# Hybrid decoder step: persistent spare weight slots for odd expert blocks, and a last down pass from spare slots into another PSUM bank

**Profile.** One profiled execution on the slowest core, in us unless ns is written; L12 is line 12 of the kernel. 1 busy time (PEld: TensorE's weight loads), 2 busy tenths in 40 slices (PEclk: granted clock), 3 DMA queues, 4 the chain that ended last, 5 costly groups with the idle time before them and its releaser, 6 DMA issues.

```text
span 1293.6 us, 19123 instructions
## 1 busy us (share of the span) xinstructions
PE 1231.8 (95%) x7387; PEld 554.9 (43%) x7387; DVE 512.0 (40%) x1055; ACT 241.8 (19%) x411; POOL 68.5 (5%) x149
## 2 busy tenths in 40 slices
PE   7999989989999999999999999999999999999995
PEld 5887757655433333333333333333333333333321
DVE  1184776254554333333333333333333333333344
ACT  3223611321611111111111111111111111111103
POOL 3002102001310000000000000000000000000000
PEclk9999999999999999999999999999999999999999
DMA  9343307419699999999999999999999999999994
GB/s 304 132 142 130 130 7 210 173 54 352 265 377 398 430 429 429 427 429 428 429 429 430 429 427 427 430 429 429 430 428 428 426 430 430 428 429 428 426 386 164
DMA packets 62436, 450.56 MB, mean 348 GB/s; under 512 B 9410, under 2 KB 18744, under 8 KB 36056
## 3 DMA queue, kind: packets, MB, share of 16 engines
q1 hardware_dynamic: 57332, 446.17, 83.7%
q10 hardware_dynamic: 5068, 3.89, 1.2%
HBM read 443.88 MB, written 6.26 MB: 348 GB/s over the span
## 4 chain that ended last, share of the span: by engine, by line
DMA 40%; PE 26%; DVE 3%; issue 2%; ACT 0%; SPq 0%; DVEq 0%; ACTq 0%
DMA ring<-in_w_gu 37%; PE ps L1059 17%; PE ps L1086 5%; DMA ring<-in_w_down 2%; PE ps L999 2%; PE ps L1022 1%; DVE x_tok L1840 1%; PE ps L1038 1%; DVE proj L1815 1%; DVE proj L1809 1%; PE ps L1046 0%; DVE x_tok L1906 0%; PE ps L1013 0%; DVE proj L1814 0%; SPq L390 0%
## 5 line engine op out<-in xcount | busy, mean ns | idle before, releaser
L1059 PE MATMUL ps<-ring,proj 128*64 128x512 f32 x2024 | 459.0, 595 | 19.8 <-DMA ring<-in_w_gu 19.6
L1059 PEld LDWEIGHTS ps<-ring,proj 128*64 128x64 f32 x2024 | 139.2, 136 | 256.8 <-issue 218.4
L1086 PE MATMUL ps<-ring,proj 128*64 128x512 f32 x1024 | 245.7, 602 | 1.9 <-DMA ring<-in_w_down 1.9
L1840 DVE TENSOR_TENSOR x_tok<-x_tok,ps 96x512 f32<-96x512 f32 x192 | 122.6, 679 | 84.0 <-PE ps L1022 79.5
L1808 DVE TENSOR_SCALAR proj<-ps 128x512 f32<-128x512 f32 x32 | 22.1, 691 | 302.1 <-PE ps L1059 301.2
L1086 PEld LDWEIGHTS ps<-ring,proj 128*64 128x64 f32 x1024 | 63.9, 136 | 115.9 <-issue 105.3
L1350 ACT ACTIVATE proj<-ps,wide 128x512 f32<-128x512 f32 x32 | 22.0, 687 | 435.5 <-DVE wide L1823 423.2
L650 PE MATMUL ps<-feat,ring 128*128 128x280 f32 x384 | 97.0, 404 | 0.0
L618 PE MATMUL ps<-feat,ring 128*128 128x280 f32 x384 | 93.5, 406 | 0.2 <-DVEq L1415 0.2
L618 PEld LDWEIGHTS ps<-feat,ring 128*128 128x128 f32 x384 | 74.1, 194 | 19.1 <-DVE feat L1414 0.5
L650 PEld LDWEIGHTS ps<-feat,ring 128*128 128x128 f32 x384 | 71.2, 191 | 19.6 <-issue 3.3
(11 more groups left out here) (379 smaller groups left out, 1010.7 us busy)
## 6 DMA issues: line engine op xcount, KB each, us to landing
ring<-in_w_gu SPq DMA_DIRECT2D x116, 2048.0 KB, 25.0
ring<-in_w_down SPq DMA_DIRECT2D x63, 2048.0 KB, 23.4
ring<-in_w_in SPq DMA_DIRECT2D x11, 2048.0 KB, 8.9
ring<-in_w_gu SPq DMA_DIRECT2D x21, 1024.0 KB, 8.9
ring<-in_w_in SPq DMA_DIRECT2D x2, 1024.0 KB, 8.8
out<-states SPq DMA_DIRECT2D x1, 2048.0 KB, 8.7
ring<-in_w_oa SPq DMA_DIRECT2D x1, 2048.0 KB, 9.0
ring<-in_w_ob SPq DMA_DIRECT2D x1, 2048.0 KB, 11.7
```

The source lines that it names most:

```text
L1059: last = mm(bank(j // 2)[64 * (j % 2):64 * (j % 2) + 64, :], xgT[:, k % 4, k // 4, :], w[:, 512 * j:512 * j + 512], start=False, stop=k == ...
L1086: last = mm(bank(4)[64 * j:64 * j + 64, :], h[:, k % 4, 64 * (k // 4):64 * (k // 4) + 64], ring[:, KT + k // 2, n:n + 512], start=False, s ...
L1840: tt(x, x, bank(banks[i][j])[0:TP, :], ALU.add).then_inc(sg["comb_taken"], 1)
```

**Old kernel.**

| what | value |
|---|---|
| time, median of 3 runs | 1296.76 us (1295.3 to 1298.88) |
| the profiled execution | 1295.45 us, span 1293.6 us, granted TensorE clock 0.998 |
| TensorE matmul busy | 1231.8 us (95%) |
| chain that ended last | DMA 40%, PE 26% |
| w_gu loads of 2048 KB | 116, median 25.0 us from issue to landing |
| w_gu loads of 1024 KB into the ring | 21, median 8.9 us |
| w_down loads of 2048 KB | 63, median 23.4 us |

**Reference program.**

```python
def expert_block(args):
    xb, e = args
    gu = xb @ w_gu[e] + b_gu[e]                  # 1024 x 2048, float32
    gate, up = gu[:, :D_FF], gu[:, D_FF:]
    gate = jnp.minimum(gate, SWIGLU_LIMIT)
    up = jnp.clip(up, -SWIGLU_LIMIT, SWIGLU_LIMIT)
    hmid = (up + 1.0) * gate * jax.nn.sigmoid(SWIGLU_ALPHA * gate)
    return hmid @ w_down[e] + b_down[e]          # 1024 x 1024, float32
...
y = jnp.zeros((T + 1, D), f32).at[row_tok].add(y_rows.astype(f32) * row_gate[:, None])
```

**Modification.** Two spare pairs of slots (4 MiB) lie in `states` and `proj`; the small tiles that lay there move to `feat` and to other parts of `proj`. Odd blocks up to 29 take their first four gate/up slots from the spare pairs, even blocks from the ring, so these loads are issued two blocks ahead, and the loops of SyncE and TensorE take two blocks a turn. The first spare pair of block 1 is loaded as soon as the merged rows are there. The last block's down weights go into the spare pairs, without a wait; its down pass sums in bank 2 and adds back after k = 3, 4 and 5. The broadcast load of `norm_final` is issued later, ahead of the expert loop.

```diff
--- before.py
+++ after.py
@@ -137,9 +137,9 @@
-        xnT = proj[:, GA_:GA_ + KT, :]
         projf = proj[:].rearrange("p f t -> p (f t)")
-        extra = (statesf[:, 0:2048], statesf[:, 2048:4096], featf[:, 0:2048], projf[:, 10368:12416])[0:3]
+        xnT = projf[:, 10240:10240 + KT * T].rearrange("p (k t) -> p k t", k=KT)
+        spare = [a.rearrange("p (s n) -> p s n", s=2) for a in (statesf[:, 0:4096], projf[:, 6144:10240])]
...
-            def gu_load(e, k):
-                sp.dma_start(ring[:, k, :], gu_rows(e, k // 2)[:, k % 2]).then_inc(w_arrived[k], 16)
+            def spare_load(e, q):
+                sp.dma_start(spare[q], gu_rows(e, q)).then_inc(sg[f"spare_in{q}"], 16)
 
             def gu_load2(e, q):
...
+            def spare_down(e, q):
+                src = w_down[0][bass.ds(e, 1), 512 * q:512 * q + 512, :].rearrange("a p n -> (a p) n")
+                sp.dma_start(spare[q].rearrange("p s (j n) -> p s j n", j=2),
+                             src.rearrange("(p s j) n -> p s j n", p=128, s=2)).then_inc(sg[f"spare_in{q}"], 16)
+
             def gu_loads(b, e):
                 for q in range(KT // 2):
                     sp.wait_ge(sg["gu_used"], GU0 + 8 * b - 8 + 2 * q + 2)
-                    gu_load2(e, q)
+                    sp.dma_start(ring[:, 2 * q:2 * q + 2, :], gu_rows(e, q)) \
+                        .then_inc(sg[f"late_in{q}"] if q < 2 else w_arrived[2 * q], 16)
 
             def down_loads(b, e):
                 for q in range(2):
@@ -407,34 +413,45 @@
 
             for q in range(2):
                 sp.sem_inc(w_arrived[KT + 2 * q], 16)
-            for k in range(4):
-                gu_load(0, k)
+                sp.sem_inc(sg[f"late_in{q}"], 16 * (NE - 1))
+            for q in range(2):
+                gu_load2(0, q)
 
             sp.wait_ge(sg["gB_done"], NCH)
             sp.wait_ge(sg["prompt_stored"], 32)
-            for k in (6, 7):
-                gu_load(0, k)
+            gu_load2(0, 3)
             sp.wait_ge(sg["conv_stored"], 144)
             for q in range(2):
                 down_load(0, q)
+            sp.wait_ge(sg["merged_ready"], KT)
+            spare_load(1, 1)
             sp.wait_ge(sg["mix_done"], 2 * NI)
-            for k in (4, 5):
-                gu_load(0, k)
-
-            for k in range(len(extra)):
-                sp.dma_start(extra[k], gu_rows(1, k // 2)[:, k % 2]).then_inc(sg[f"wx_in{k}"], 16)
-            for k in range(len(extra)):
+            gu_load2(0, 2)
+            spare_load(1, 0)
+
+            def behind_pass(b, first, last):
+                for q in range(KT // 2):
+                    sp.wait_ge(sg["gu_used"], GU0 + 8 * b + 2 * q + 2)
+                    if q < 2:
+                        first(b + 2, q)
+                    else:
+                        gu_load2(b + 1, q)
+                if last:
+                    down_loads(b, b)
+
+            for k in range(4):
                 sp.wait_ge(sg["gu_used"], GU0 + k + 1)
-                sp.sem_inc(w_arrived[k], 16)
-                gu_load(2, k)
-            for b in (1, 2):
-                for k in range(len(extra), KT):
-                    sp.wait_ge(sg["gu_used"], GU0 + KT * b - KT + k + 1)
-                    gu_load(b, k)
-            down_loads(1, 1)
-            with sp.Fori(3, NE - 1) as b:
-                gu_loads(b, b)
-                down_loads(b - 1, b - 1)
+                sp.dma_start(ring[:, k, :], gu_rows(2, k // 2)[:, k % 2]).then_inc(w_arrived[k - k % 2], 16)
+            for q in (2, 3):
+                sp.wait_ge(sg["gu_used"], GU0 + 2 * q + 2)
+                gu_load2(1, q)
+            with sp.Fori(1, NE - 3, 2) as b:
+                behind_pass(b, spare_load, True)
+                behind_pass(b + 1, gu_load2, True)
+            for q in (2, 3):
+                sp.wait_ge(sg["gu_used"], GU0 + 8 * (NE - 3) + 2 * q + 2)
+                gu_load2(NE - 2, q)
+            down_loads(NE - 3, NE - 3)
...
@@ -445,14 +462,8 @@
                 gu_loads(b, expert(b))
                 down_loads(b - 1, expert(b - 1))
             e = expert(nb - 1)
-            sp.wait_ge(sg["down_used"], DOWN0 + 4 * nb - 6)
-            down_load(e, 0)
-            for s in range(2):
-                sp.wait_ge(sg["down_used"], DOWN0 + 4 * nb - 5 + s)
-                src = w_down[0][bass.ds(e, 1), 512:1024, :].rearrange("a p n -> (a p) n")
-                sp.dma_start(ring[:, KT + 2 + s, :].rearrange("p (j n) -> p j n", j=2),
-                             src.rearrange("(p s j) n -> p s j n", p=128, s=2)[:, s]) \
-                    .then_inc(sg["last_in"] if s else w_arrived[KT + 2], 16)
+            for q in range(2):
+                spare_down(e, q)
             sp.wait_ge(sg["prompt_stored"], 32)
...
-            def gate_up(b, turn=False, share_of=None, next_rows=True, from_extra=False, add_of=None, paired=False):
+            def gate_up(b, count01, spared=False, late=False, turn=False, share_of=None, next_rows=True, add_of=None):
                 pe.wait_ge(sg["sel_gu_ready"], b + 1)
...
                 for k in range(KT):
-                    w = ring[:, k, :]
-                    if from_extra and k < len(extra):
-                        w = extra[k]
-                        pe.wait_ge(sg[f"wx_in{k}"], 16)
-                    elif paired:
-                        pe.wait_ge(w_arrived[k], 16 * (b + 1) if k % 2 == 0 else 48)
-                    else:
-                        pe.wait_ge(w_arrived[k], 16 * (b + 1))
+                    if k % 2 == 0:
+                        if k < 4 and spared:
+                            pe.wait_ge(sg[f"spare_in{k // 2}"], count01)
+                        else:
+                            pe.wait_ge(w_arrived[k], count01 if k < 4 else 16 * (b + 1))
+                            if k < 4 and late:
+                                pe.wait_ge(sg[f"late_in{k // 2}"], 16 * (b + 1))
+                    w = spare[k // 2][:, k % 2, :] if k < 4 and spared else ring[:, k, :]
                     for j in range(4):
                         last = mm(bank(j // 2)[64 * (j % 2):64 * (j % 2) + 64, :], xgT[:, k % 4, k // 4, :],
                                   w[:, 512 * j:512 * j + 512], start=False, stop=k == KT - 1)
...
-            def down(b, add_at=(0, 2, 4), turns=False, h=hidT, halves=False):
+            def down(b, add_at=(0, 2, 4), turns=False, h=hidT, spared=False, y=4):
                 pe.wait_ge(sg["sel_dn_ready"], AHEAD + b + 1)
-                pe.wait_ge(sg["y_ready"], AHEAD + b + 1)
+                if y == 4:
+                    pe.wait_ge(sg["y_ready"], AHEAD + b + 1)
                 for j in range(2):
-                    mm(bank(4)[64 * j:64 * j + 64, :], sel_dn, b3[:, 2048 + 512 * j:2560 + 512 * j], start=True, stop=False)
+                    mm(bank(y)[64 * j:64 * j + 64, :], sel_dn, b3[:, 2048 + 512 * j:2560 + 512 * j], start=True, stop=False)
                 pe.wait_ge(sg["hidT_ready"], AHEAD + b + 1)
                 for k in range(KT):
+                    w = spare[k // 4][:, k // 2 % 2, :] if spared else ring[:, KT + k // 2, :]
                     if k % 4 == 0:
-                        pe.wait_ge(w_arrived[KT + k // 2], 16 * b + 32)
-                    if halves and k == 6:
-                        pe.wait_ge(sg["last_in"], 16)
+                        if spared:
+                            pe.wait_ge(sg[f"spare_in{k // 4}"], 8 * NE)
+                        else:
+                            pe.wait_ge(w_arrived[KT + k // 2], 16 * b + 32)
                     for j in range(2):
                         n = (k % 2) * 1024 + 512 * j
-                        last = mm(bank(4)[64 * j:64 * j + 64, :], h[:, k % 4, 64 * (k // 4):64 * (k // 4) + 64],
-                                  ring[:, KT + k // 2, n:n + 512], start=False, stop=k == KT - 1)
+                        last = mm(bank(y)[64 * j:64 * j + 64, :], h[:, k % 4, 64 * (k // 4):64 * (k // 4) + 64],
+                                  w[:, n:n + 512], start=False, stop=k == KT - 1)
                     if k % 2:
                         last.then_inc(sg["down_used"], 1)
...
-            gate_up(0)
+            gate_up(0, 16)
             turn_rows(1)
-            gate_up(1, turn=True, from_extra=True)
+            gate_up(1, 16, spared=True, turn=True)
             turn_rows(2)
             down(0, ())
             pe.wait_ge(*mark["nb_ready"])
             nb = pe.value_load(nbi[0:1, 0:1], min_val=NE, max_val=NBX)
-            with pe.Fori(1, nb - 2) as b:
-                gate_up(b + 1, turn=True, share_of=b - 1, paired=True)
+            with pe.Fori(1, NE - 3, 2) as b:
+                gate_up(b + 1, 8 * b + 40, turn=True, share_of=b - 1)
                 turn_rows(b + 2)
                 down(b)
-            gate_up(nb - 1, turn=True, share_of=nb - 3, next_rows=False, add_of=nb - 3, paired=True)
+                gate_up(b + 2, 8 * b + 24, spared=True, turn=True, share_of=b)
+                turn_rows(b + 3)
```

(27 more changed lines are left out.)

**Predicted.** The weight stream was taken to bound the kernel from mid-loop on, with TensorE following. Start about 5.8 us plus end 4.3 us gave 10.1 us, rounded up for the two-block lead: 1286.0 us, likely 1280.5 to 1292.0.

**Outcome.** The kernel needs nearly the same time, 0.29% less.

The changed kernel takes 1292.7 us (median of 9 runs, 1291.74 to 1296.12) against 1297.76 us for the kernel before in the same comparison. The ratio is 0.9971, with a 95% interval of 0.9957 to 0.9985: faster by 0.29%, where 0.8% was forecast, and outside the forecast range of 1280.5 to 1292.0 us. The two medians by themselves stand at 0.9961; the ratio and the interval are those of the whole comparison, and they are used throughout. The profiled execution took 1292.45 us, its span is 1290.7 us (before 1293.6 us), both at a mean granted TensorE clock of 0.998: 2.9 us or 0.22% at equal clocks.

The account below looks back on a forecast made before the run.

Parts of the forecast that it names:

- The time falls by what the stream starts earlier: Expert loop: TensorE only follows the weight stream, so an earlier stream start and a smaller loss at the end are the gain.
- The head start itself: Start of the expert loop: the stream gains 4.9 - 2.45 + 4.2 - 0.9 = about 5.8 us.
- a spare pair loaded early: From 330 to 340 us, DMA engines busy 0.34 of the time: one spare pair can be loaded there, 4.9 us.
- a hole from 380 to 400 us filled: Only 337 and 340 GB/s were moved there; block 3's four spare loads now queue there, 4.2 us gained.
- a short gap: Behind block 1's early spare pair, two pairs remain where five slots were: up to 2.45 us idle again.
- the broadcast: The norm_final broadcast load, 96 x 4 KB, costs 0.9 us of the full stream.
- The end: 4.3 us earlier: Last down pass: its load no longer waits for slots, so it ends near 1274.8 instead of 1279.06 us.
- the two-block lead: Loads issued two blocks ahead: the reason given for rounding the 10.1 us sum up, to a time of 1286.0 us.
- The way to the other side: Spare loads of b+2 queue before b+1's second half; if the queue runs dry, 0.5 us in 31 blocks, 1302 us.
- the two terms of the forecast: Start of the expert loop, about 5.8 us, and end at the last down pass, 4.3 us; together 10.1 us.

**Why the prediction was wrong.**

**The main cause.** Nearly all of the measured gain of 0.29% is that of the new last pass; the spare slots in the loop gave TensorE nothing, because of the order in which their loads are issued. With the spare slots kept and the last pass put back the kernel took 1298.14 us, ratio to before 1.0014 (0.9995 to 1.0033). With the new last pass kept and the spare slots filled only once it took 1293.89 us, ratio 0.9976 (0.9963 to 0.9988), against 0.9971 (0.9957 to 0.9985) for the whole change. With nothing altered but the order of the loads from block 5 on, it took 1286.43 us, ratio 0.9917 (0.9894 to 0.9939); counting only executions at a mean clock of 0.995 or more, it gained 8.5 us or 0.66%.

**"The time falls by what the stream starts earlier": this step failed.** The forecast took the stream's position for TensorE's. That holds only while the stream brings the bytes in the order in which TensorE uses them, as it did before. The change issues the first half of block b+2 ahead of the second half of block b+1. Once the stream is the limit, TensorE stands at k = 4 of block b+1 and waits behind four slots that it needs a block later: 4 x 2.45 = 9.8 us. The trace has both sides: at block 29 TensorE was at 1205.79 us against 1202.27 us before, 3.5 us later, so a head start of 9.8 - 3.5 = 6.3 us, worked out from these two numbers, was used up with more. The first wait for a load shows the same. TensorE by itself needs 28.24 us a block in both kernels, so the spare slots and the loop of two blocks don't slow it, and the stream 29.37 us; TensorE first waits until 602.88 us where it was 687.28 us before, three blocks earlier, and at 1.13 us a block that is 3.4 us. At the end the four early slots come back as a stream that is done at about 1261 us, while TensorE has 86 us of work of its own left after its last wait for gate/up weights (1190.23 to 1276.08 us). The stream ended some ten microseconds earlier, the span 2.9. The Trainium skill, "DMA: Bandwidth & Descriptors", section "Queues, rings and completion order", says that each DMA engine takes descriptors in ring order; the trace agrees, in that a second half issued at 577.77 us landed at 602.88 us, 25.11 us later and 4.9 us behind the first half of the next block, whose two loads had been issued at 569.65 and 573.51 us and landed at about 593.1 and 598.0 us.

**The head start itself was sized right.** About 5.8 us were forecast for the start: a spare pair loaded early, a hole from 380 to 400 us filled, less a short gap and the broadcast. The stream moved 24.3 MB from 330 to 400 us where it had moved 21.9 MB; at 428 GB/s the difference is 5.5 us, near the 6.3 us from TensorE's position.

**"The end: 4.3 us earlier": this term was too large.** The forecast let the two halves of the last down weights land at about 1262.7 and 1267.6 us once they need not wait for slots. The trace of the kernel before rules that out for a stream that stands where it stood there: TensorE got the second half of the block before only at about 1261 us (start us, us, matmuls; in brackets the wait and its releaser).

```profile
1260.98 1.94 PE L1086 MATMUL ps<-ring,proj 128*64 128x512 f32 x8 [0.62 <-DMA ring<-in_w_down]
```

Two loads of 4.9 us behind that are 1265.8 and 1270.7 us, an estimate. With the new last pass and the spare slots filled only once, which keeps the old order, the last half landed at 1271.33 us, with TensorE 0.8 us later at block 29 than before; from the issue of that block's down loads to the end of the pass the time fell from 76.8 to 74.3 us, by 2.5 us and not by 4.3. In the changed kernel itself it fell to 70.3 us, but for another reason: TensorE was so late that the weights had landed by about 1264 us, the pass no longer waited for them, and it started when TensorE was ready, at 1265.52 us. Of these 6.5 us 3.5 pay for TensorE's lateness, and 3.0 are left. The 0.7 us added to the sum for the two-block lead came from no row, and no run shows it.

**The way to the other side had the cause but the wrong condition.** The forecast named the loads of block b+2 ahead of block b+1's second half, and put a price on it only if the stream ran dry, 0.5 us in each block. The stream never ran dry (428 GB/s from 700 to 1200 us in both kernels), and the price was paid once, not in each block: a block takes 29.37 us before and after.

**What would have been the gain with both.** With the far half first only up to block 4, and the near half first after that, the ratio gives a gain of 0.83%, close to the 10.1 us that the two terms of the forecast make together. That closeness is in part luck: half of the executions of the kernel before in that comparison had a mean clock of 0.991 or less. Among executions at 0.995 or more the gain is 8.5 us, near the 5.5 us of the head start and the 2.5 us of the last pass. Putting the near half first from the first block on doesn't do it: then the stream idles early (285 and 242 GB/s from 370 to 390 us, where the change has 424 and 435), the head start is lost, and the kernel takes 1294.07 us, ratio 0.9977 (0.9964 to 0.9989).

**To carry to other kernels.**

Where a single stream of loads is the limit, count not how far ahead the stream is, but what stands in it ahead of the next bytes that are needed: a slot loaded one block early delays what stands behind it by its own time (here 2.45 us). Far-ahead loads are worth issuing while the stream would otherwise idle, and should stand behind the near ones once it is full. And follow the gain to the engine that ends last; a stream that is done early with that engine still at work shows that the order, not the rate, is at fault.

**What the runs showed of the hardware.**

The granted TensorE clock falls in some executions in one stretch, between the mixer and the expert loop. In the profiled execution of the kernel whose order of loads changes at block 5 it was 0.73 from 340 to 350 us and 0.59 from 350 to 360 us, between the levels of 2.4 and 1.2 GHz; TensorE had been busy for all of the 10 us before and for 9.13 and 9.21 of 10 us in the two stretches. In that of the changed kernel it was 1.00 in both, with TensorE busy 8.60 and 8.92 us. The busy time doesn't tell the two apart: it is longer because the same matmuls take longer at the lower clock (twelve at one line 2.77 us against 1.49 us). Up to the fall, at about 345 us, both had the same run of matmuls, and the last wait in it was 0.78 us in both. The first ring slot was refilled 2.6 us later in the one than in the other (357.99 and 355.40 us), and the stream moved 277 and 166 GB/s instead of 187 and 353 in these 20 us. It makes a good part of the spread: the runs of the kernel before in the last comparison took 1291.53 us at a mean clock of 0.997 and 1301.96 us at 0.988. Why it falls in one execution and not in another was not tried.

It fell at the end of the loop as well, in the kernel with the spare slots and the old last pass: 0.50 from 1270 to 1276 us, after TensorE, waiting for the last down weights, had been busy for 1.67 of the 4 us from 1266 to 1270 us. Eight matmuls of the last pass took 3.68 us there, where the kernel before, with a clock of 1.00, took 1.94 us.
